# First norms of prompt tiles 1 to 3 and second norms of tiles 0 and 1: transposed by the DMA engines

## The edit

For the first norms of tiles 1 to 3 and the second norms of tiles 0 and 1 the 16 TensorE transposes of a block become one `dma_start_transpose` of the 128x2048 bf16 rows, SBUF to SBUF, issued by SyncE, and the two gain products from PSUM become one in place in SBUF. These are 20 blocks of 128 rows. The first norm of tile 0, the second norms of tiles 2 and 3 and both norms of the running streams stay as they are. The steps are paced anew: tile 1's first norm starts one unit earlier and with a gap of 4 beats, not 10; the drain ahead of the joint projections of tiles 1 and 2 comes two units later for tile 2; the second norms of tiles 0 and 1 have four scratch places, not two, and start when all four blocks have been added up.

```diff
+def flips(job):
+    kind, T = job[0], job[1]
+    return T.p and (T.id > 0 if kind == "n1" else T.id < 2)
...
+    def beats(k):
+        start = bg["beat"]
+        while not bg["rush"] and bg["beat"] < start + k:
+            yield "w"
+
+    def norm1_flip(T, xs, xn, blocks=None, gap=4, loaded=False):
...
+        yield from beats(gap)
+        before = None
+        for b in range(4):
+            job = ("n1", T, b, xs[b % n], xn, None if blocks is None else blocks[b % 2])
+            steps.append(("norm.scale", job))
+            if b + n < 4:
+                steps.append(("x.load", T, xs[(b + n) % n], b + n, (b + n) % n))
+            yield
+            if before is not None:
+                steps.append(("norm.gain", before))
...
+            yield from beats(1)
+            steps.append(("norm.flip", job))
+            before = job
+            yield
+            yield from beats(4)
+        yield from beats(2)
+        steps.append(("norm.gain", before))
...
+    def norm2_flip(T):
+        at, job = bg["beat"], [("n2", T, b, None, None, None) for b in range(4)]
+        for beat, what, b in ((1, "scale", 0), (2, "scale", 1), (3, "flip", 0), (3, "scale", 2), (4, "flip", 1), (4, "scale", 3),
+                              (5, "flip", 2), (6, "flip", 3), (9, "gain", 0), (10, "gain", 1), (11, "gain", 2), (12, "gain", 3)):
+            while not bg["rush"] and bg["beat"] < at + beat:
+                yield "w"
+            steps.append(("norm." + what, job[b]))
+            yield
...
     def norm2(T, b, at_once):
+        if flips(("n2", T)):
+            if b == 3:
+                lanes["n"].append(norm2_flip(T))
+            return
...
-    p12([PT[0]], 0, 8, "A", pre0, {(3, 0): lambda: lanes["n"].append(norm1(PT[1], [("x0", 0), ("x0", 1)], [("xnA", 0)], None, 10))})
+    p12([PT[0]], 0, 8, "A", pre0, {(2, 0): lambda: lanes["n"].append(norm1(PT[1], [("x0", 0), ("x0", 1)], [("xnA", 0)], None, 4))})
...
-    drain("n")
-    p12(PT[1:3], 0, 8, "A", None, None, 2)
+    p12(PT[1:3], 0, 8, "A", None, {(0, 2): lambda: drain("n")}, 2)
...
+            elif k == "norm.gain":
+                job = s[1]
+                x, xn, dst, LB, sc, gcol, t0 = norm_of(job)
+                h = turn_to(dst, t0)
+                dve.wait_ge(*Q["par"].at("par"))
+                dve.wait_ge(*turned(job))
+                TT(h, h, par[:, gcol:gcol + 16].unsqueeze(2).broadcast_to([128, 16, 128]), ALU.mult).then_inc(*vn("h", *norm_key(job), 1))
...
+            elif k == "norm.flip":
+                job = s[1]
+                x, xn, dst, LB, sc, gcol, t0 = norm_of(job)
+                sp.wait_ge(*vn.at("xn", *norm_key(job)))
...
+                sp.wait_ge(*Q[f"fl{job[2]}"].last())
+                nc.sync.dma_start_transpose(out=turn_to(dst, t0), in_=xn[:, :]).then_inc(*Q[f"fl{job[2]}"](*norm_key(job)))
```

More of the change, by code:

```diff
@@ L234, in norm_block @@
         yield
+    def beats(k):
[3 more added lines that the diff above has]
+    def norm1_flip(T, xs, xn, blocks=None, gap=4, loaded=False):
+        n = len(xs)
+        if not loaded:
+            for b in range(min(n, 4)):
+                steps.append(("x.load", T, xs[b % n], b, b % n))
+        yield from beats(gap)
[8 more added lines that the diff above has]
+                steps.append(("norm.gain", before))
+                if blocks is not None:
+                    steps.append(("h.store.block", T, b - 1, blocks[(b - 1) % 2]))
+                yield
[6 more added lines that the diff above has]
+        steps.append(("norm.gain", before))
+        if blocks is not None:
+            steps.append(("h.store.block", T, 3, blocks[1]))
+        else:
+            steps.append(("h.store", T))
+        yield
+    def norm2_flip(T):
[5 more added lines that the diff above has]
+            steps.append(("norm." + what, job[b]))
+            yield
     def norm1(T, xs, xns, blocks=None, gap=4, loaded=False):
+        if flips(("n1", T)):
+            yield from norm1_flip(T, xs, xns[0], blocks, gap, loaded)
+            return
         n = len(xs)
@@ L794, in emit @@
         "yp0", "yp1", "yp2", "yp3", "yp0b", "yp1b", "yp2b", "yp3b", "ys0", "ys0b", "oC", "on", "oS", "Cin", "nin", "Sin",
-        "omp", "ocp", "oms", "ocs")}
[1 row of a table added]
     blocked = lambda b, off: b.v(off, BF16, 4, 16, 128)
@@ L830, in norm_of @@
             return x_view(x)[0:T.rows, :], xn_view(xn), hT_of(T) if hb is None else hb_view(hb), T.rows, b, PO_GMIX, b * T.rows if hb is None else 0
-        xn2 = b_hg.v(8192 + b % 2 * 4096, BF16, 2048) if T.id < 3 else b_aa.v(12288 - b % 2 * 4096, BF16, 2048)
+        xn2 = b_hg.v((b + 2) % 4 * 4096 if T.id < 2 else 8192 + b % 2 * 4096, BF16, 2048) if T.id < 3 else b_aa.v(12288 - b % 2 * 4096, BF16, 2048)
         return x_of(T)[0:T.rows, b, :], xn2, h2_of(T), T.rows, 8 + b if T.p else 12, PO_GFFN, b * T.rows
@@ L884, in emit @@
     norm_key = lambda job: (job[0], job[1].id, job[2])
+    turned = lambda job: Q[f"fl{job[2]}"].at(*norm_key(job)) if flips(job) else pn.at("turn", *norm_key(job), 1)
+    turn_to = lambda dst, t0: dst[:, t0 // 128, :, :] if dst.blocked else dst[:, :, t0:t0 + 128]
     def tensor_program():
@@ L1323, in scalar_program @@
                     act.wait_ge(*vd.at("x", job[1].id, job[2], "uT", 0, 3))
-                place = job[4] or ("n2", job[1].id < 3, job[2] % 2)
+                place = job[4] or ("n2", job[1].id < 3, (job[2] + 2) % 4 if job[1].id < 2 else 2 + job[2] % 2)
                 if place in xn_user:
-                    act.wait_ge(*pn.at("turn", *xn_user[place], 1))
-                xn_user[place] = norm_key(job)
+                    act.wait_ge(*turned(xn_user[place]))
+                xn_user[place] = job
                 A(out=xn[0:LB, :], in_=x, func=AF.Square, accum_out=sq).then_inc(*an("sum", *norm_key(job)))
@@ L1923, in sync_program @@
                     copy("gsts", gS[T.id].rearrange("g h n -> (g h) n"), rq.buf.v(0, F32, 64)[0:8, :], "G")
+            elif k == "norm.flip":
+                job = s[1]
+                x, xn, dst, LB, sc, gcol, t0 = norm_of(job)
+                sp.wait_ge(*vn.at("xn", *norm_key(job)))
+                if job[0] == "n1" and job[1].id == 2:
+                    sp.wait_ge(*vn.at("xn", "n1", 1, 3))
+                if job[5] is not None and job[2] >= 2:
+                    sp.wait_ge(*Q[f"hs{job[2] % 2}"].at(3, job[2] - 2))
+                sp.wait_ge(*Q[f"fl{job[2]}"].last())
+                nc.sync.dma_start_transpose(out=turn_to(dst, t0), in_=xn[:, :]).then_inc(*Q[f"fl{job[2]}"](*norm_key(job)))
             elif k == "h.store.block":
```

## What the kernel has to compute

```python
def _rmsnorm(x, g):
    xf = x.astype(jnp.float32)
    y = xf * lax.rsqrt(jnp.mean(xf * xf, axis=-1, keepdims=True) + EPS)
    return (y * g.astype(jnp.float32)).astype(x.dtype)

def _layer(...):
    h = _rmsnorm(x, g_mix)                    # the first norm
    proj = h @ w_in
    ...                                       # mLSTM and HGRN2 mixers, u = gated merge
    x = x + u @ w_out
    h2 = _rmsnorm(x, g_ffn)                   # the second norm
    return x + jnp.square(jax.nn.relu(h2 @ w_ff1)) @ w_ff2, ...
```

## Baseline

| | |
|---|---|
| time, median of 3 runs | 4010.57 us (4008.58 to 4466.65) |
| profiled execution: own time, its slowest core (core 1, die 0) | span 4334.1 us, granted TensorE clock 0.905 |
| the same execution, die 0, median of its cores | 4328.0 us, clock 0.903 |
| the same execution, die 1, median of its cores | 4003.4 us, clock 0.992 |
| core 7, slowest of die 1 | span 4006.3 us, clock 0.991 |
| TensorE busy over all, core 7 | 3880.15 us |
| VectorE, ScalarE, GpSimd busy, core 7 | 1377.68, 1385.88, 261.56 us |

### Its profile

The page is one execution under the profiler, slowest core; times in us unless marked ns, Lnnn a source line. Parts: engine busy times, 40 slices in busy tenths (PEclk is TensorE's granted clock), DMA queues, the critical chain, the costliest instruction groups (busy, mean ns, idle before and its releaser), DMA issues.

```text
span 4334.1 us, 56483 instructions; the slowest of 8 cores (3998.9 to 4334.1 us)
## 1 busy us (share of the span) xinstructions
PE 4219.8 (97%) x22890; PEld 1990.7 (46%) x22890; DVE 1378.3 (32%) x2568; ACT 1387.5 (32%) x2757; POOL 261.6 (6%) x496
## 2 busy tenths in 40 slices
PE   7899999999999999999999999999999999999999
PEld 3444444444544444444444444444444444544444
DVE  4436742242344222433432213224323211211002
ACT  4456762034433120534331212423333210301212
POOL 1000000000000000000000000000000000000000
PEclk9999999999999999999998888888888888888887
DMA  9966699999998999799987887677666756555554
GB/s 195 193 159 134 123 196 203 168 164 167 171 165 155 169 188 192 143 170 174 159 159 142 161 165 145 139 145 147 135 135 148 175 108 125 100 117 108 107 117 103
DMA packets 122849, 657.51 MB, mean 152 GB/s; under 512 B 15012, under 2 KB 37540, under 8 KB 51940
## 3 DMA queue, kind: packets, MB, share of 16 engines
q0 software_dynamic: 70848, 514.92, 67.7%
q1 hardware_dynamic: 33000, 117.28, 8.4%
q10 hardware_dynamic: 18748, 21.70, 2.1%
HBM read 1106.84 MB, written 58.74 MB: 269 GB/s over the span
## 4 chain that ended last, share of the span: by engine, by line
PE 89%; DMA 6%; DVE 2%; ACT 2%; issue 1%; POOL 0%; ACTq 0%; POOLq 0%; SPq 0%; DVEq 0%
PE psb L917 52%; PE psb L929 32%; DMA wslot<-wu 4%; PE psb L926 1%; DMA rr<-vS 1%; DMA xt<-xp 1%; PE psb L1021 1%; ACT rr L106 1%; DVE rr L94 1%; PE psb L1083 0%; PE psb L1100 0%; DMA rr<-gfin 0%; ACT rq L106 0%; DMA gS<-aa 0%; ACT aa L106 0%
## 5 line engine op out<-in xcount | busy, mean ns | idle before, releaser
L917 PE MATMUL psb<-ht,wslot 128*128 128x512 bf16 x4096 | 983.5, 405 | 26.9 <-DMA wslot<-wu 16.8
L929 PE MATMUL psb<-wslot,aa 128*128 128x512 bf16 x4096 | 1002.8, 410 | 0.0
L917 PE MATMUL psb<-uh,wslot 128*128 128x512 bf16 x4032 | 980.4, 408 | 0.0
L917 PEld LDWEIGHTS psb<-ht,wslot 128*128 128x128 bf16 x4096 | 418.1, 103 | 568.7 <-issue 294.2
L929 PEld LDWEIGHTS psb<-wslot,aa 128*128 128x128 bf16 x4096 | 418.6, 103 | 540.4 <-issue 323.4
L917 PEld LDWEIGHTS psb<-uh,wslot 128*128 128x128 bf16 x4032 | 410.6, 103 | 525.0 <-issue 292.8
L91 DVE TENSOR_TENSOR xt<-psb,xt 128x512 f32<-128x512 f32 x320 | 221.3, 691 | 1116.7 <-PE psb L929 1116.3
L1829 POOL DMA_DIRECT2D wslot<-wu x488 | 259.3, 536 | 4006.8 <-PE psb L917 2417.5
L106 ACT ACTIVATE rq<-psb 128x512 f32<-128x512 f32 (+1 forms) x320 | 167.0, 522 | 839.8 <-PE psb L917 826.2
L106 ACT ACTIVATE aa<-psb 128x512 f32<-128x512 f32 x160 | 95.4, 596 | 573.9 <-PE psb L917 573.1
L91 DVE TENSOR_TENSOR rr<-psb,aa 128x512 f32<-128x512 f32 x128 | 88.5, 692 | 581.0 <-PE psb L917 581.0
(11 more groups left out here) (224 smaller groups left out, 2915.3 us busy)
## 6 DMA issues: line engine op xcount, KB each, us to landing
wslot<-wu POOLq DMA_DIRECT2D x488, 1024.0 KB, 13.8
xt<-xp SPq DMA_DIRECT2D x25, 1024.0 KB, 22.1
yp<-xt SPq DMA_DIRECT2D x12, 1024.0 KB, 13.3
ht<-hS SPq DMA_DIRECT2D x20, 512.0 KB, 12.6
fS<-aa SPq DMA_DIRECT2D x8, 1024.0 KB
rr<-fS ACTq DMA_DIRECT2D x16, 512.0 KB, 18.3
vS<-aa SPq DMA_DIRECT2D x8, 512.0 KB
kS<-aa SPq DMA_DIRECT2D x8, 512.0 KB, 12.9
```

Source lines behind the costliest of these rows:

```text
L917: ins = nc.tensor.matmul(out, lhsT=w(kw0 + i, j * 128, (j + 1) * 128), rhs=src[:, :, kc, :] if src.blocked else src[:, kc, 0:n], start=(i ...
L929: ins = nc.tensor.matmul(PSF(bank_of(g), 0, 512, m), lhsT=src[:, b, kc, :] if src.blocked else src[:, kc, b * m:(b + 1) * m], rhs=w(kc, 0, ...
```

## Expected

TensorE was taken as the bound nearly everywhere. 18.7 us saved by 256 transposes, some 3 us of waits saved on tile 2, minus 4 us in the head, gave about 18 us net: 3993 us, range 3965 to 4045.

## On the chip

New time over old: 1.0368, so slower.

The changed kernel takes 4167.78 us (median of 4 runs, 4137.47 to 4581.66); the original in the same rounds took 4009.57 us. The ratio is 1.0368, 95% interval 1.0334 to 1.0401: 3.7% slower. (In some executions of every kernel here, the original too, the cores of one die show a lower granted clock than the others, as in the 4581.66 us, and these are left out of every ratio.) In the profiled execution, 4164.15 us, the eight cores spread from 4060.3 to 4163.1 us, where die 1 of the original, at a clock of 0.992, lay within 3998.9 and 4006.3 us. So every core lost some 55 us or more, and the worst one 100 us beyond that.

What follows compares the result with a forecast made beforehand.

Steps and rivals of the forecast that it cites:

- strongest rival: Full stretches: transposing transfers take some 10 us of all 16 engines each, 200 us in all, delaying weights; about 4100 us; chance 0.09.
- the price of a transfer: All twenty transfers: each 0.5 MB priced as ordinary hardware-queue traffic, 1.5 us of all 16 engines.
- The slack: Sixteen transfers outside the full head, 24 us in stretches with DMA share 0.81 to 0.93, were to mostly vanish in slack.
- The gain: 320 transposes off TensorE at 0.073 us, 23.4 us; with waits at most 29 us; about 18 us net expected.
- the bound in the long stretches: TensorE bounds nearly everywhere, busy 398.48 of 400 us between 1000 and 1400 us; work removed there shortens the span one for one.
- VectorE's products: The gain products only change place and cost nothing, as VectorE is busy a third of the time.
- tile 1's transposes: Head, DMA share 1.02: 4.7 us less TensorE work mostly becomes longer waiting for weights, so nothing was counted as saved.

## Looking back

### Why the prediction was wrong

The prediction said 3993 us in a range of 3965 to 4045, and the kernel took 4167.78 us, 3.7% more than the original. Its strongest rival, with a chance of 9%, had the direction and nearly the price: transposing transfers at 10 us of all 16 engines each, which delay weights, and 4100 us. Measured were 7.3 us each. But of the way it named, late weights, the trace shows only a part: in the three stretches that lost time TensorE waited 63 us for weights and 141 us for ScalarE or VectorE.

**The main cause.** A transposing DMA of 0.5 MB is cheap in this kernel only where the DMA engines have room. Weights stream through them (74.6% of the span in the original, a share of 1.02 in the full stretch at the head), and there one transpose lasted up to 47 us and held SyncE's queue for 43 us; in the middle stretch one held it for 53 us. ScalarE and VectorE stood in line behind these transfers, stores and loads behind their issue, and TensorE behind all of them. With the weight traffic halved and the transposes kept, the loss vanished: 3942.1 us against 3948.0 us for the original so lightened, on the die with the same clock in both. With plain copies in place of the transposes it vanished too (ratio 0.9985). So it needs full engines, and it needs what a transposing transfer has and a plain copy has not; small packets are one part of that, about 1.0% of the 3.7%.

**The step that failed** is the price of a transfer and what it leads to. The prediction priced it as ordinary traffic, 1.5 us of all 16 engines for 0.5 MB, and let most of that vanish in slack. Plain copies at these places took 2.2 us, the transposes 7.3 us, in 2080 packets each, and 4.6 us where the weight traffic was halved. The Trainium skill, in Advanced Engine Details and Errata, section X-Bar Transpose (TRN2), says that transposing transfers on this chip are as fast as regular ones; here the measurement decides, and they took 3.3 times as long.

**The slack was misread as well.** The prediction put sixteen of the twenty transfers into stretches with a DMA share of 0.81 to 0.93. The four of tile 3's first norm lie between 640 and 920 us, where the share was 1.00 in the original (core 7; TensorE's busy time first, granted clock, DMA share and GB/s last):

```profile
640.00:920.00 280.00, 271.23 (x1299) 123.69 (x1298) 74.70 (x98) 50.58 (x76) 20.77 (x38) 0.99 1.00 186
```

That stretch lost the most on the slowest core: 185.58 us busy instead of 271.23.

**A step that was missing** is the waiting in order. The prediction asked only how much DMA time the transfers take from the weights. But the transposes moved from TensorE, where the 16 of a block cost some 1.2 us of busy time (16 times 0.073 us), to a transfer for which engines stand in line:

- ScalarE waited 35.3 us at once for the scratch rows, and TensorE 22.2 us for ScalarE. VectorE waited with the gain product (74.4 us at once in the middle stretch, 49.9 us in two waits between 1040 and 1160 us). With the same transfers, but neither ScalarE nor VectorE waiting for them, the ratio fell from 1.0368 to 1.0200. This brought the head back (107 to 124 of 150 us busy on cores 0 to 3, not 66 to 112), but neither the middle nor the second norm.
- The rest is SyncE's held queue, with stores and loads late behind it (in that same run one issue of a transpose held it for 57.6 us in the chain of waits), and late weights: in the changed kernel one weight wait of 57.6 us on core 6, the longest landing of a weight load 84.0 us against 35.8 in that stretch of the original. How the rest divides between these two was not separated by a run.

**The small packets** are one part of the slowness. Copies of the same rows in 2048 pieces of 256 bytes, which do not transpose, cost 1.0% (1.0037 to 1.0164), and in the full head they lasted as long as a transpose (45.45 and 46.72 us). The Trainium skill, in DMA: Bandwidth & Descriptors, section Queues, rings and completion order, says that a DMA engine takes turns between its queues packet by packet. By that rule, as an estimate, a queue of small packets gets a small share of the bytes beside one of large packets; in the profile's count the mean packet is 7.3 KB on the weights' queue (514.92 MB in 70,848) and some 250 bytes in the transposes. That the small copies land late agrees with it; whether the profile's packets are those of the rule, no run shows. It does not explain why the weights themselves were late beside transposes (47.8 to 84.0 us for the longest load in the middle stretch on six of eight cores) and not beside as many small plain packets (27.8 us at most). What makes a transpose dearer than the small pieces (7.3 against 2.7 us of engine time) was not tried apart and stays open.

**The clock** was not in the sum. In the original it was granted at 0.99 to 1.00 between 640 and 1160 us; in the changed kernel it was 0.82 from 640 to 920 us and 0.77 from 1040 to 1160 us. It fell while TensorE stood still: between 1100 and 1150 us, with TensorE busy 7.65 us of 50, it was 0.53, near the lower of its two levels (1.2 of 2.4 GHz). The products behind a hole ran slower: the 53 behind the wait of 22.20 us took 13.49 us, 0.255 us each, where 234 took 50.00 us, 0.214 us each, at the full clock.

**The gain** was over-sized: 18 us net, from 0.073 us a transpose, were forecast. With the plain copies, which remove the same 320 transposes and nearly all of the new cost, the kernel gained 6 us, and with light weights the difference was 6 us as well. There TensorE's busy time fell by 9.7 us (3861.7 to 3852.0 us on core 5 of each), not by 23.4. The mean of a group's busy time was not what taking its members away gave back; why is not shown.

**What held:** TensorE was the bound in the long stretches (with the plain copies it is busy 398.48 of 400 us between 1000 and 1400 us, as in the original), and VectorE's products cost nothing by changing place, as the plain copies show. That tile 1's transposes would bring nothing in the head was not tried apart; with the plain copies TensorE was busy 122.75 of 150 us there, with the original 127.88.

### What to carry to other kernels

Before work is moved from a compute engine to the DMA engines, look at the DMA share of the very stretch, and price the transfer by a row of its own kind and packet size, not by the megabytes of ordinary traffic. Then ask who stands in order behind its end (a single scratch buffer makes an engine wait that never touches the result) and what stands behind its issue in the same queue. With several cores, the slowest counts: these transposes landed after 4.3 to 81.2 us on core 6, and with the second norms alone transposed by DMA one core took 4009.1 us and another 4080.5 us, so the worst transfer sets the time.

### What the runs showed of the hardware that was not expected

- The issue of a transposing transfer is not short: 1.7 to 53 us on SyncE's queue for one of 0.5 MB beside the full weight traffic, and 12.4 us at the most beside half of it, where an ordinary issue took 0.33 us. In the original no issue of SyncE took more than 2.4 us on core 7.
- Ordinary copies in pieces of 256 bytes show the same hold against full engines: 14.84 us for two issues, and 27.46 us for the 0.5 MB store issued next, which took 0.57 us to issue behind a plain copy.
- The same transposes landed after 4.3 us at the least and 81.2 us at the most in the changed kernel (core 6), and 4.3 and 29.5 us with half the weight traffic.
- Weights were late beside transposing transfers, and not beside as many small plain packets: the longest landing of a 1 MB weight load between 640 and 920 us was 84.0 us beside transposes (core 6), 27.8 us beside the small plain copies (core 4), 35.8 us in the original (core 7).
